# A hybrid attention layer: first conditioning as columns, last rotary chunk copied, loads of the second product reordered, attention signals by head

### What does this kernel compute?

```python
ada = (c @ w_ada[l] + b_ada[l]).reshape(B, N_ADA, D)[:, :, None, :]
shift_m, scale_m, gate_m = ada[:, 0], ada[:, 1], ada[:, 2]
shift_f, scale_f, gate_f = ada[:, 3], ada[:, 4], ada[:, 5]

h = rms_norm(x, g_pre_mix[l]) * (1.0 + scale_m) + shift_m
proj = h @ w_in[l]
qa, ka, va, qb, kb, vb, f_logit, gate_logit = jnp.split(proj, IN_OFFSETS, axis=-1)
qa = rope(qa.reshape(B, S, A_Q_HEADS, HEAD_DIM), positions)
ka = rope(ka.reshape(B, S, A_KV_HEADS, HEAD_DIM), positions)
o_a = sliding_window_gqa_sinks(qa, ka, va, sinks[l])        # va, vb, qb, kb reshaped by head
o_b = forgetting_attention(qb, kb, vb, log_sigmoid(f_logit + b_f[l]))
gates = jax.nn.sigmoid(gate_logit).reshape(B, S, N_BRANCHES, D)
merged = gates[:, :, 0] * (o_a @ w_branch_a[l]) + gates[:, :, 1] * (o_b @ w_branch_b[l])
x = x + gate_m * rms_norm(merged @ w_out[l], g_post_mix[l])

h = rms_norm(x, g_pre_ffn[l]) * (1.0 + scale_f) + shift_f
g_part, u_part = jnp.split(h @ w_ffn_in[l], 2, axis=-1)
y = (jax.nn.silu(g_part) * u_part) @ w_ffn_out[l]
x = x + gate_f * rms_norm(y, g_post_ffn[l])
```

### What does the change do?

The four blocks of the first conditioning are made as columns only: TensorE's own chunks go through `ada_part` with w_ada as the stationary operand and c as one moving column, accumulated in PSUM with the rest; VectorE takes 4, 4, 4 and 3 chunks of the blocks 0, 2, 1 and 3. One chunk of the value weights, not two, is split ahead of the first `h`. ScalarE normalises two of the last four rows of x, VectorE the other two. The rotary of the last chunk reads a copy that ScalarE takes from PSUM at step 2, and VectorE makes its parts at steps 4 to 12, not -1 to 3. VectorE signals each head of a row of B by itself, and the exponentials and one bank's next projection wait by head. At the end of the first feed-forward product SyncE issues the first ten loads of the second product ahead of the last-but-one store of weight sums and the last load of weights, and the buffer that has to wait for these sums is used eighth, not third. Some semaphores are merged (left out below).

```diff
...
@@ -215,7 +214,7 @@
     dn_raw = [at(f"dn_raw{r}", o, [P, NT]) for r, o in enumerate(raw_at)]
-    dn_at = [R0 + 88 * KB, W0, W0 + 16 * KB] + [R0 + 8 * n * KB for n in range(RING - 3)]
+    dn_at = [R0 + 88 * KB, W0] + [R0 + 8 * n * KB for n in range(RING - 3)] + [W0 + 16 * KB]
     da_hl = [[at(f"da_{h}{n}", o + 2 * i * KB, [P, NT], F32R) for i, h in enumerate(("hi", "lo"))] for n, o in enumerate(dn_at)]
@@ -255,6 +254,12 @@
 
+    def rows_taken(n):
+        return n if n <= A_T else A_T + 2 * (n - A_T)
+
+    def head_taken(r, h):
+        return A_T + 2 * (r - A_T) + h + 1
+
     def banks(r):
@@ -291,9 +296,11 @@
     ADA_PIECES = (2, 2, 2, 4)
-    ADA_DVE = ((0, 0, KD), (2, 0, 4), (1, 0, KD), (3, 0, 4))
+    ADA_ORDER = (0, 2, 1, 3)
+    ADA_DVE = ((0, 0, 4), (2, 0, 4), (1, 0, 4), (3, 0, 3))
+    N_COLS = len(ADA_ORDER) + 1
     N_ACC = len(ADA_DVE)
-    N_WV_AHEAD = 2
+    N_WV_AHEAD = 1
 
@@ -315,9 +322,11 @@
 
-    fills = {7: ([-7], -5), 8: ([-5], -3), 9: ([-3], 3), 10: ([5, 7, 9], 10), 11: ([11, 13, 15], 16),
+    fills = {7: ([-7], -5), 8: ([-5], -3), 9: ([-3], 12), 10: ([5, 7, 9], 10), 11: ([11, 13, 15], 16),
              12: ([17, 19, 21], 22), 13: ([26, 28, 30], 31)}
-    LAST_ROPE = {-1: (0,), 0: (1,), 1: (2,), 2: (3,), 3: (4,)}
+    LAST = N_ROPE - 1
+    LAST_COPY = 2
+    LAST_ROPE = {4: (1,), 6: (2,), 8: (3,), 10: (4,), 12: (0,)}
     PAIR_FILL = ({0: 5, 1: 6, 2: 6, 3: 6, 4: 1}, {5: 9, 6: 6, 7: 5, 8: 4},
...
@@ -563,9 +572,9 @@
                     sp.wait_ge(cum_out, 16)
-                    sp.wait_ge(proj_taken, N_ROPE)
-                else:
-                    sp.wait_ge(s_taken, A_T + NTOK * pb)
+                    sp.wait_ge(last_rope, 1)
+                else:
+                    sp.wait_ge(s_taken, rows_taken(A_T + NTOK * pb))
                 sp.dma_start(cs[:, :], ncum_dram[2 * pb:2 * pb + 2, :].partition_broadcast(P)).then_inc(cum_in, 16)
@@ -726,12 +735,12 @@
             order_of_loads = list(load_no)
-            store_w2(KF - 2)
-            load_w2(KF - 1)
             store_ff(FT - 3, 1, 4 + 2 * (FT - 2))
             sp.wait_ge(fs_lo, NPR * NW)
             for m, what in order_of_loads[:10]:
                 load_down(m, what, order_of_loads)
+            store_w2(KF - 2)
+            load_w2(KF - 1)
             store_ff(FT - 2, 0, 4 + 2 * (FT - 1))
@@ -825,7 +834,10 @@
                 hi, lo = chunk_dst(j)
-                pool.wait_ge(proj_taken, j + 1)
+                if j < LAST:
+                    pool.wait_ge(proj_taken, j + 1)
+                else:
+                    pool.wait_ge(last_rope, 1)
                 pool.tensor_tensor(a[:, :], a[:, :], b[:, :], ALU.add).then_inc(rope_sum, 1)
@@ -927,7 +939,7 @@
                 act.wait_ge(rstd_ok, half + 1)
-                for t in range(4 * half, 4 * half + 4):
+                for t in range(4 * half, 4 * half + (2 if half else 4)):
                     ins = nc.scalar.activation(xin[:, t], xin[:, t], ACT.Copy, scale=rstd[:, t:t + 1])
@@ -962,9 +974,6 @@
             norm_rows(0)
-            for i in range(2):
-                act.wait_ge(row_ready, i + 1)
-                nc.scalar.activation(adarow[:, i], PS[0:1, 6 + i], ACT.Copy).then_inc(row_ok, 1)
             for k in range(N_WV_AHEAD):
@@ -1007,9 +1016,9 @@
                 i = r % NTOK
-                act.wait_ge(s_taken, r + 1)
                 act.wait_ge(rden_ok, r - 3)
                 for h in range(2):
+                    act.wait_ge(s_taken, head_taken(r, h))
                     ins = nc.scalar.activation(s_row[i][:, h], s_row[i][:, h], ACT.Exp, bias=nm[:, r % 4, h:h + 1],
@@ -1049,20 +1058,28 @@
 
-            act.wait_ge(absz_ok, 1)
-            nc.scalar.activation(ez[:, :, :], absz[:, :, :], ACT.Exp, scale=-1.0).then_inc(ez_ok, 1)
-            act.wait_ge(onep_ok, 1)
-            nc.scalar.activation(lnp[:, :, :], onep[:, :, :], ACT.Ln).then_inc(lnp_ok, 1)
+            act.wait_ge(ln_args, 1)
+            nc.scalar.activation(ez[:, :, :], absz[:, :, :], ACT.Exp, scale=-1.0).then_inc(ln_parts, 1)
+            act.wait_ge(ln_args, 2)
+            nc.scalar.activation(lnp[:, :, :], onep[:, :, :], ACT.Ln).then_inc(ln_parts, 1)
+            def copy_last():
+                act.wait_ge(proj_ready, LAST + 1)
+                act.wait_ge(proj_taken, LAST)
+                act.wait_ge(rope_done, LAST - 1)
+                nc.scalar.activation(rope_ab[rope_slot(LAST)][0][:, :], PS[:, chunk_bank(LAST)], ACT.Copy).then_inc(proj_taken, 1)
+
             for gp in range(FIRST, NG + 2):
                 if 0 <= gp < NG:
                     group_hi(gp)
                 for u, at_step in enumerate(o_step):
                     if at_step + 1 == gp:
                         out_half(u)
+                if gp == LAST_COPY:
+                    copy_last()
                 for j in evac_at[gp]:
                     if j >= N_PROJ:
                         act.wait_ge(proj_ready, j + 1)
-                        act.wait_ge(s_taken, N_S)
+                        act.wait_ge(s_taken, rows_taken(N_S))
                         nc.scalar.activation(sg[:, j - N_PROJ], PS[:, chunk_bank(j)], ACT.Sigmoid).then_inc(g_done, 1)
@@ -1227,7 +1244,7 @@
                 n = m % RING
-                if m == 2:
+                if m == RING - 1:
                     act.wait_ge(w2_sum, 4 * KF)
@@ -1303,10 +1320,8 @@
                 size = KD // ADA_PIECES[j]
-                if nth == 2:
-                    dve.wait_ge(ada_used, 1)
-                elif nth == 3:
-                    dve.wait_ge(row_ready, 1)
+                if nth >= 2:
+                    dve.wait_ge(ada_used, nth - 1)
                 acc = ada_acc[:, nth % 2]
...
@@ -1360,6 +1375,10 @@
             norm_scale(1)
+            dve.wait_ge(rstd_ok, 2)
+            for t in (6, 7):
+                ins = nc.vector.tensor_scalar(xin[:, t], xin[:, t], rstd[:, t:t + 1], None, ALU.mult)
+            ins.then_inc(xn_ok, 1)
             v_lo_part(0)
@@ -1387,6 +1406,19 @@
 
+
+            def rope_last(parts):
+                raw, swapped = rope_ab[rope_slot(LAST)]
+                cols = slice(chunks[LAST][1] * NT, (chunks[LAST][1] + 1) * NT)
+                dve.wait_ge(proj_taken, LAST + 1)
+                for part in parts:
+                    if part:
+                        o, i = 32 * (part - 1), 32 * ((part - 1) ^ 1)
+                        nc.vector.tensor_tensor(swapped[o:o + 32, :], raw[i:i + 32, :], cs[i:i + 32, 1, cols], ALU.mult).then_inc(dve_step, 1)
+                        step[0] += 1
+                    else:
+                        dve.wait_ge(dve_step, step[0])
+                        nc.vector.tensor_tensor(raw[:, :], raw[:, :], cs[:, 0, cols], ALU.mult).then_inc(last_rope, 1)
 
@@ -1438,7 +1470,7 @@
                                                          accum_out=nm[:, r % 4, h:h + 1])
-                ins.then_inc(s_taken, 1)
+                    ins.then_inc(s_taken, 1)
 
...
@@ -1518,7 +1550,7 @@
                 if gp in LAST_ROPE:
-                    rope_products(N_ROPE - 1, LAST_ROPE[gp])
+                    rope_last(LAST_ROPE[gp])
                 for j in evac_at[gp]:
...
@@ -1907,14 +1939,14 @@
             nc.tensor.transpose(PS[:, 5, 0:88], prow[:, :], ident[0:88, 0:88]).then_inc(prow_ready, 1)
-            def ada_row(j, pieces, first, last):
+            def ada_part(j, ks):
                 size = KD // ADA_PIECES[j]
-                for i in pieces:
-                    pe.wait_ge(ada_in[j][i], 16)
-                    for k in range(size * i, size * (i + 1)):
-                        ins = nc.tensor.matmul(PS[0:1, 4 + j], pcols[:, k:k + 1], wada[:, j, k],
-                                               start=first and k == size * pieces[0], stop=last and k == size * (i + 1) - 1
-                                               and i == pieces[-1])
+                for k in ks:
+                    if k == ks[0] or k % size == 0:
+                        pe.wait_ge(ada_in[j][k // size], 16)
+                    for oc in range(4):
+                        ins = nc.tensor.matmul(PS[:, 4, 4 * j + oc:4 * j + oc + 1], wada[:, j, k, oc * P:(oc + 1) * P], pcols[:, k:k + 1],
+                                               start=False, stop=j == ADA_ORDER[-1] and k == KD - 1 and oc == 3)
                 return ins
@@ -1925,30 +1957,20 @@
 
-            def ada_rest(nth):
-                pe.wait_ge(acc_ready, nth + 1)
-                return nc.tensor.matmul(PS[0:1, 4 + ADA_DVE[nth][0]], ones[:, 0:1], ada_acc[:, nth % 2], start=False, stop=True)
-
-            def row_columns(j, last):
-                pe.wait_ge(row_ok, j - 1)
-                for oc in range(4):
-                    ins = nc.tensor.matmul(PS[:, 4, 4 * j + oc:4 * j + oc + 1], adarow[0:1, j - 2, oc * P:(oc + 1) * P],
-                                           ones[0:1, 0:1], start=False, stop=last and oc == 3)
-                return ins
-
             pe.wait_ge(pcols_ok, 1)
```

(48 more changed lines are left out.)

### Where does the old version spend its time?

The page is one execution under the profiler, slowest core; times in us unless marked ns, Lnnn a source line. Parts: engine busy times, 40 slices in busy tenths (PEclk is TensorE's granted clock), DMA queues, the critical chain, the costliest instruction groups (busy, mean ns, idle before and its releaser), DMA issues. The chain is left out here.

```text
span 1475.4 us, 19818 instructions
## 1 busy us (share of the span) xinstructions
PE 1408.2 (95%) x6915; PEld 1153.4 (78%) x6923; DVE 982.1 (67%) x1427; ACT 550.8 (37%) x1119; POOL 585.8 (40%) x475
## 2 busy tenths in 40 slices
PE   4899999899999999999999999999999999999998
PEld 2898777777777888888877788888888887788886
DVE  4676777555563656676755686667776664788768
ACT  3721367555454000011333443333333332564543
POOL 0315834333336445334302217777777775000000
PEclk9899999999999999999999999999999999999999
DMA  9400021111302744444222233444444445875763
GB/s 349 138 15 15 23 79 37 58 36 51 114 23 72 196 118 143 112 115 130 86 100 100 86 114 115 133 130 128 133 137 131 132 143 176 296 248 192 252 234 114
DMA packets 174635, 184.63 MB, mean 125 GB/s; under 512 B 15872, under 2 KB 128600, under 8 KB 174048
## 3 DMA queue, kind: packets, MB, share of 16 engines
q1 hardware_dynamic: 168336, 178.87, 38.2%
q10 hardware_dynamic: 6224, 4.77, 1.0%
HBM read 147.94 MB, written 35.68 MB: 124 GB/s over the span
## 5 line engine op out<-in xcount | busy, mean ns | idle before, releaser
L891 POOL TENSOR_TENSOR ws_lo<-s_tmp,ws_hi 128x512 fp32r<-128x512 f32 x76 | 116.4, 1531 | 88.2 <-ACT ws_hi L1167 88.2
L1457 DVE TENSOR_TENSOR pt_lo<-PS,pt_hi 128x512 fp32r<-128x512 f32 (+3 forms) x128 | 74.5, 582 | 97.5 <-ACT pt_hi L1024 97.1
L1893 PE MATMUL PS<-db_hi,da_hi 128*128 128x512 f32 x308 | 120.7, 392 | 5.3 <-DVE sl L1750 5.3
L1893 PE MATMUL PS<-T_hi,ws_hi 128*128 128x512 f32 x320 | 124.5, 389 | 0.0
L1893 PE MATMUL PS<-T_lo,ws_hi 128*128 128x512 f32 x320 | 124.5, 389 | 0.0
L1893 PE MATMUL PS<-T_hi,ws_lo 128*128 128x512 f32 x320 | 124.5, 389 | 0.0
L1893 PE MATMUL PS<-db_lo,da_hi 128*128 128x512 f32 x308 | 120.5, 391 | 0.0
L1893 PE MATMUL PS<-db_hi,da_lo 128*128 128x512 f32 x308 | 120.3, 391 | 0.0
L1893 PE MATMUL PS<-act_hi,w_hi 128*128 128x512 f32 x288 | 113.1, 393 | 0.8 <-DVE w_lo L1695 0.8
L803 POOL CAST w_hi<-wraw 128x1024 fp32r<-128x1024 f32 x39 | 42.6, 1093 | 175.1 <-PE PS L1893 112.3
L1893 PE MATMUL PS<-act_hi,w_lo 128*128 128x512 f32 x288 | 112.1, 389 | 0.0
(11 more groups left out here) (312 smaller groups left out, 3716.8 us busy)
## 6 DMA issues: line engine op xcount, KB each, us to landing
dn_raw<-ff_dram SPq DMA_DIRECT2D x66, 256.0 KB, 4.1
adaraw<-in_w_ada_dram SPq DMA_DIRECT2D x32, 512.0 KB, 4.0
wraw<-in_w_in_dram SPq DMA_DIRECT2D x25, 512.0 KB
wraw<-in_w_ffn_in_dram SPq DMA_DIRECT2D x24, 512.0 KB, 4.9
ff_dram<-sl SPq DMA_DIRECT2D x22, 512.0 KB, 5.9
w2t<-in_w_ffn_out_dram SPq DMA_DIRECT2D x22, 512.0 KB, 6.4
w2sum_dram<-w2s SPq DMA_DIRECT2D x11, 1024.0 KB, 5.8
dn_raw<-w2sum_dram SPq DMA_DIRECT2D x44, 256.0 KB, 4.7
```

The lines of the kernel that those rows point to most:

```text
L891: pool.tensor_tensor(ws_hl[i][1][:, :, :], left(par, i), ws_hl[i][0][:, :, :].bitcast(F32), ALU.subtract)\
L1457: nc.vector.tensor_tensor(pt_hl[gp % 3][1][:, 0:n], PS[:, 4 + gp % 2, 0:n], pt_hl[gp % 3][0][:, 0:n].bitcast(F32), ALU.subtract).then_inc( ...
L1893: ins = nc.tensor.matmul(out_ap, lhs[a], rhs[b], start=first and i == 0, stop=last and i == 2)
```

### What were the times without the change?

| | before |
|---|---|
| time, median of 3 runs | 1477.89 us (1477.03 to 1478.04) |
| the profiled execution | 1477.19 us, span 1475.4 us |
| TensorE busy | 1408.2 us, 95% |
| VectorE busy | 982.1 us, 67% |
| GpSimd busy | 585.8 us, 40% |
| ScalarE busy | 550.8 us, 37% |

### What happened to the run time?

New time over old: 1.0033, so close to no change.

The kernel became slower: 1480.64 us (median of 10 runs, 1477.81 to 1484.93) against 1477.24 us before (10 runs, 1475.14 to 1478.15), a ratio of 1.0033 with a 95% interval of 1.0024 to 1.0041. The profiled execution took 1480.29 us, its span 1478.6 us, 3.2 us more than before.

A forecast was written before the change was run, and what follows sets the result against it. Bounds: a TensorE chain in the conditioning, TensorE's waits on DVE in attention, the first operand's load in the second product. +2.8 - 2.5 - 3 - 3.3 = -6, taken as -5: 1473 us, range 1468 to 1488.

The forecast's parts named there:

- 16 such sets: Conditioning, after the transposes: TensorE makes 13 chunks and three sets of columns, 16 x 1.0 = 16 us.
- a loss of 2.8 us: Conditioning: DVE's chain becomes a TensorE chain and a_mix comes near 42.6, not 39.86, even if the clock stays up.
- not 1 to 2: Conditioning: the part of the first block ahead of the transposes (4 chunks) pushes them back by 1 to 2 us.
- an idle engine: Conditioning: four one-column matmuls took 1.87 us, not 1.05, in the first row, where TensorE had been idle.
- That way: Conditioning: one-column matmuls don't hold the clock up; 30 us follow the transposes, a_mix 16 us late, about 1485 us; slower 0.35.
- The copied last rotary chunk: Attention: takes 0.7 us pieces out of the crowded early steps, where one ostage wait was 2.5 us; gains about 2.5 us.
- Signals by head: Attention: lets the four waits on nm (5.1 us) shorten; gains about 3 us.
- the first wait (5.3 us): Second product: TensorE idles 5.3 us since DVE stood on the first operand's load; issued some 8 us earlier, it goes.
- a new one at the sixth step: Second product: sixth step's loads still follow the store of the last weight sums, so only about 3.3 us stay gained.

### Why was the prediction wrong?

**The main cause.** The kernel is slower because TensorE makes 17 chunks of the first conditioning as one-column matmuls, 13 of them at half clock: a_mix, which all work waits for, comes at 52.86 us, not 39.86. With the conditioning alone undone, the kernel took 1467.3 us, 0.56% less than before; with the conditioning alone put into the kernel before, 1487.3 us, 0.81% more. That it is the clock was shown by adding work: with 85 matmuls of 512 columns added, 67 of them among the one-column ones, the granted clock stayed at 1.00, eight one-column records with none of the added ones in between took 0.95 us and not 1.84, a_mix came at 46.3 us, 6.6 us earlier, and the kernel took 1475.78 us, as long as before (ratio 1.0002).

**The step that failed.** The prediction priced four one-column matmuls at 1.05 us, the time they took once before, right after dense work. It put 16 such sets (13 chunks and three sets of columns of VectorE's sums) behind the transposes, 16 us, and so a_mix near 42.6 us, a loss of 2.8 us. The measured loss was 13.0 us. The 16 sets took 24.2 us (28.40 to 52.61), since four such matmuls took 1.7 us (6.96 us for 16) from 32 us on, when the clock had fallen to 0.50 with TensorE fully busy. At the pace of the first four chunks behind the transposes (3.60 us for 16 matmuls) the sets would have taken 14.4 us, so by this estimate some 10 of the 13.0 us are the clock. The transposes also began 2.95 us later than before, not 1 to 2, since the first block ran at the slow pace too (6.99 us).

The trace before had both prices, 1.05 us and 1.87 us; the prediction put the second down to an idle engine and gave a slower kernel a chance of only 0.35. That way was named with its mechanism (one-column matmuls don't hold the clock up) and a time of 1485 us; its 16 us late were 13.0, since the clock stood up for the first 3.5 us behind the transposes, and the price at half clock was 1.7 and not 1.87 us.

**A busy engine at half clock.** In 48 to 50 us of the changed kernel TensorE counted as busy for 2.00 of 2.00 us, and the clock stood at 0.50. The Trainium skill, "TensorE: Matmul & The Clock Gate", section "Part 1: The HAM clock gate", has it that the throttled state is the default and that activity releases it. The trace agrees: the clock stood at 1.00 with the added matmuls. Section "Why this matters for your kernels" of the same page of the Trainium skill advises to keep TensorE busy continuously. By the row of 48 to 50 us, an engine that counts as busy was not enough here.

**What the prediction left out.** From a_mix to the first projection took 41.3 us before and 38.0 us after. VectorE now normalises two of the last four rows of x. In the kernel before, TensorE waited 1.5 us for these rows, a wait that the changed kernel doesn't have. With the conditioning alone put into the kernel before, that wait was still there and the stretch took 39.7 us; so the rows are worth about half of the 3.3 us. The rest fits the clock, which stood at 0.50 in 44 to 48 us of the kernel before, but its share wasn't measured by itself.

**Attention: right in one half.** The copied last rotary chunk was to gain 2.5 us in branch A. Between the first projection and the first transposed row of B, the changed kernel's delay shrank by 2.4 us. The longest wait on ostage went from 2.5 to 1.3 us; the rest fits the clock, whose mean was 0.83 in 180 to 190 us, behind that wait, before and 1.00 in the same stretch of work after. So the size came out for a reason that was in part not the predicted one, and the copy wasn't run by itself. Signals by head were to gain 3 us in branch B, and gained 0.9. The step that failed is that the waits shorten: the four waits on nm (5.1 us) went, but the projections they held up now come earlier, and TensorE stands instead at the transposes until GpSimd has normalised the row, 4.6 us in all against 1.0. In the trace, each of the four waits of 1.26 us gave way to one of 0.47 to 1.07 us at the transposes some 5 us later.

**Second product: right in kind, its size not firm.** The prediction had the first wait (5.3 us) go, a new one at the sixth step, and 3.3 us left. The stage became 4.4 us shorter, with a new wait of 2.5 us. With the old order of loads in the changed kernel the stage took 216.7 us against 212.2. Part of the gain is the clock: before, it fell to 0.50 in 1255 to 1260 us after the wait, and the first steps ran slowly; after, it stood at 1.00. With the new order and the conditioning undone the stage took 213.2 us. With the new order and the matmuls added it took 216.7 us: the sixth step waited 4.2 us there, the clock fell to 0.71 and 0.61 around it, and nothing was left of the gain.

The sum of the gains (3.3, 2.4, 0.9 and 4.4 us, less the 1.2 us of the fallen clock further on) is 9.8 us; against 13.0 us lost that leaves the 3.2 us by which the span grew. That 9.8 stands near the predicted 8.8 (2.5, 3 and 3.3) is luck: 3.3 us of it were not predicted, and 2.1 us of the predicted gain in branch B didn't come.

### What carries over to other kernels?

A price read off a row holds only at the clock of that row: where a change turns a stretch of TensorE into many matmuls of few columns, work the sum out at half clock as well, and take the lower clock as the likely one when nothing dense stands between them, as here from 32 us on. A stretch of TensorE that is "100% busy" isn't a full one: compare the time per record of the same shape at two places before moving work to that engine. And test the parts of a mixed change apart: here the other parts together gained 0.56% and one hid it.

### What did the runs show of the hardware that was not expected?

- Added work made a stretch shorter: with 85 matmuls more, the conditioning ended 6.6 us earlier, since the clock stayed at 1.00. Eight one-column records with none of them in between took 0.95 us, against 1.84 in the changed kernel.
- In these traces the granted clock can't be read ahead of its first change. In 14 to 28 us of the changed kernel it stands at 1.00, but 32 one-column records took 6.99 us, the pace that stands beside 0.50 later on. With the old order of loads, 30 to 32 us still show 1.00 at 11 records in 2 us, and 40 to 50 us show 1.00 at 48 records in 10 us. The pace per record tells the clock there.
- The same code ended its conditioning at 52.86 us in one execution and at 56.2 us in another, by whether the pace had come up behind the transposes: the next 32 records took 3.74 us in the first and 6.83 us in the second. That fits the wider spread of the changed kernel's times (7.1 us, against 3.0 us before). The run whose conditioning ended at 56.2 us shows the higher mean granted clock, 0.995, as the slow stretch ahead of the first change is counted at 1.00. Two of the changed kernel's ten runs show 0.996 and took 1482.96 and 1484.93 us; the other eight show 0.986 to 0.988, with a median of 1480.55 us. But only one of the ten was traced, and one of the eight took 1484.25 us.
